# The gate projection of a streaming encoder layer, moved from the input stage to the samples' attention

## What was changed

`project` makes only keys, values and queries, 18 blocks. Beside keys and values VectorE computes h = x * gain * rms in place, and SP stores it to `h_scratch`. In `window_prompt` SP loads h back, in tiles, over the heads of kT and v_tok that are no longer read (`load_x`), after the first weight block of z has been split by GpSimd in `diff_prompt`. The caches now go in quarters of 1 MB (`unit`) through a ring of five; a quarter's place is loaded again when the matmuls that read it are done (`k_used`, `v_used`). `Band` only takes over tables that `Ahead` held.

In the samples' stage h is split into x_hi and x_lo run by run (ScalarE; VectorE and GpSimd). The z product of one block is three units of 24 matmuls, one for each run of 384 tokens, with two PSUM banks in turn, and TensorE runs three units in each sample. A unit's result goes through ScalarE's sigmoid, VectorE's product, and GpSimd's multiplication into qo; the samples' 128 columns of z are kept in SBUF for the merge. Weights have one w_raw, loaded by ScalarE's queue. turn(i) and average(i) now follow scores(i) in the same sample; `prob` and `turned` are single, `post` shares a bank with `mixed`.

```diff
 NQ = 8
-NB_IN = NZ + 2 * NKV + NQ
-G_KV = NZ // 2
-G_Q = G_KV + NKV
+NB_IN = 2 * NKV + NQ
 G_IN = NB_IN // 2
...
+            plane = attention.enter_context(nc.sbuf_tensor("plane", [P, 2 * KT * TOK], F32))
+            split = nc.alloc_sbuf_tensor_at("split", [P, 2 * KT * TOK], F32R, offset=at)
+            kT = plane[:, 0:5 * TOK].rearrange("p (b t) -> p b t", b=5)
+            v_tok = plane[:, 5 * TOK:10 * TOK].rearrange("p (t c) -> p t c", t=TT)
+            upper = plane[:, 10 * TOK:]
+            x_raw, _ = gate_operands(plane)
+            x_lo, x_hi = gate_operands(split)
+            diff_q = DiffQ(nc, attention, early, lam_in, tables)
+            project(nc, xT, w_in, gains, tables, h_dram, vnew_dram, kT_out, vT_out,
+                    ka_cache, va_cache, rolled_k, rolled_v, qo, kT, v_tok, upper, consts, gain, w_slot, diff_q)
+            ahead = Ahead(nc, attention, x_raw, diff_q.neg_lam, sinks, tables, kb_cache, vb_cache,
...
+        merge(nc, w_slot, early, xT, pT, w_out, w_gate, w_ple, yT, qo, ident, ones, g_sub, g_post, g_ple)
+
+
+def gate_operands(plane):
+
+
+    def tiles(first):
+        return plane[:, first:first + TOK].rearrange("p (t c) -> p t c", c=P)
+
+    values = plane[:, 5 * TOK:10 * TOK].rearrange("p (t c) -> p t c", t=TT)
+    early = [tiles((1 + k) * TOK) for k in range(4)] + [values[:, :, (1 + k) * P:(2 + k) * P] for k in range(4)]
+    late = [tiles(0), values[:, :, 0:P]] + [tiles((10 + k) * TOK) for k in range(6)]
+    return early, late
...
+            for j in range(NB_IN):
+                r = j % 2
+                wait(sp, w_lo_done, j - 1)
+                sp.dma_start(w_raw[r], w_in[NZ + j]).then_inc(w_in_sem[r], 16)
...
+                k = j - 5
+                if 0 <= k < KT:
+                    sp.wait_ge(h_done, k + 1)
+                    sp.dma_start(h_dram[k], x_raw[:, k, :]).then_inc(h_stored, 16)
...
+                k = j - 1
+                if 0 <= k < KT:
+                    dve.wait_ge(added, KT // 2 + 1)
+                    dve.scalar_tensor_tensor(out=x_raw[:, k, :], in0=x_raw[:, k, :], scalar=g_pre[:, k:k + 1],
+                                             in1=rms, op0=ALU.mult, op1=ALU.mult).then_inc(h_done, 1)
...
+                dve.wait_ge(h_stored, 16 * KT)
...
+        self.ring = mk.sb("ring", [P, self.UNITS * BH * 512])
...
+    def load_unit(self, sp, u):
+
+        item, part = divmod(u, self.PER_ITEM)
+        half = part % 2
+        if part < 2:
+            source = self.caches[0][item][:, :, half * 512:(half + 1) * 512]
+        else:
+            source = self.caches[2][item][:, half * 4:(half + 1) * 4, :]
+        sp.dma_start(self.unit(u), source).then_inc(self.unit_in[u % self.UNITS], 16)
...
+    def load_x(self, sp):
+        for k in range(KT):
+            sp.dma_start(self.x_raw[k], self.h_dram[k].rearrange("p (t c) -> p t c", c=P)).then_inc(self.x_in, 16)
...
+    def split_first(self, pool):
+        raw, hi, lo = self.w_slot
+        pool.wait_ge(self.w_arrived, 16)
+        pool.tensor_copy(hi[:], raw[:]).then_inc(self.first_split, 1)
+        pool.wait_ge(self.first_split, 1)
+        pool.tensor_tensor(lo[:], raw[:], hi[:].bitcast(F32), ALU.subtract).then_inc(self.first_split, 1)
...
+            ahead.load_weight(sp, 0)
...
+            ahead.keep_new_keys(pool, kT)
+            ahead.split_first(pool)
...
-            sp.wait_ge(ahead.own_zeroed, 2)
+            sp.wait_ge(ahead.kept, 3)
+            ahead.load_weight(sp, 1)
             for item in range(2):
...
+                ahead.load_small_keys(sp, item)
+                ahead.load_small_values(sp, item)
+            for unit in range(ahead.UNITS):
+                ahead.load_unit(sp, unit)
+            ahead.load_x(sp)
...
+            for u in range(ahead.UNITS, ahead.PER_ITEM * DEC):
+                item, part = divmod(u, ahead.PER_ITEM)
+                if part == 0 and item >= 2:
+                    sp.wait_ge(scored, item - 1)
+                    ahead.load_small_keys(sp, item)
+                    sp.wait_ge(av_done, item - 1)
+                    ahead.load_small_values(sp, item)
+                last_item, last_part = divmod(u - ahead.UNITS, ahead.PER_ITEM)
+                if last_part < 2:
+                    sp.wait_ge(k_used, 2 * last_item + last_part + 1)
+                else:
+                    sp.wait_ge(v_used, 2 * last_item + last_part - 1)
+                ahead.load_unit(sp, u)
...
+            def x_low(n):
+                for k in BY_POOL:
+                    pool.wait_ge(x_hi_done, KT * n + k + 1)
...
+            def low(b):
+                pool.wait_ge(w_hi_done, b)
...
+            def gate(u):
+                b, n = divmod(u, NCH)
+                pool.wait_ge(multiplied, u + 1)
+                first, size = n * RUN, min(RUN, SEQ - n * RUN)
+                pool.tensor_tensor(qo[:, b, first:first + size], qo[:, b, first:first + size],
+                                   swish[u % 2][:, 0:size], ALU.mult).then_inc(gated, 1)
+                if size < RUN:
+                    pool.tensor_copy(z[:, b, :], swish[u % 2][:, size:RUN]).then_inc(gated, 1)
...
+            for i in range(DEC):
+                if i > 0:
+                    gate(NCH * i - 1)
+                low(i + 1)
+                gate(NCH * i)
+                gate(NCH * i + 1)
+                if i + 2 < DEC:
+                    pool.wait_ge(scored, i + 1)
+                    pool.wait_ge(gated, gates_through(NCH * i + 1))
+                    sample_q.place(pool, i + 2, i % 2)
+                    pool.wait_ge(q_ready, PLACES * (i + 3))
+            gate(NU - 1)
...
+            def unit(u):
+                b, n = divmod(u, NCH)
+                if b == 0:
+                    pe.wait_ge(ahead.first_split, 2)
+                elif n == 0:
+                    pe.wait_ge(w_lo_done, b)
+                wait(pe, multiplied, u - 1)
+                out = tiles(acc[:, u % 2, 0:RUN])
+                for k in range(KT):
+                    if b == 0:
+                        pe.wait_ge(x_hi_done, KT * n + k + 1)
+                        if k in BY_POOL:
+                            pe.wait_ge(x_lo_pool, len(BY_POOL) * n + BY_POOL.index(k) + 1)
+                        else:
+                            pe.wait_ge(x_lo_dve, by_dve_before[KT] * n + by_dve_before[k] + 1)
+                    last = three_passes(pe, out, w_hi[b % 2][:, k, :], w_lo[b % 2][:, k, :],
+                                        run_of(x_hi[k], n), run_of(x_lo[k], n),
+                                        start=(k == 0), stop=(k == KT - 1))
+                last.then_inc(product, 1)
...
+            def turn(i, j):
+                if j == 0:
+                    pe.wait_ge(exp_done, 3 * (i + 1))
+                    if i == 0:
+                        pe.wait_ge(padded, 1)
+                    wait(pe, out_dve, i)
+                elif j == 1:
+                    wait(pe, out_act, 2 * i)
+                else:
+                    pe.wait_ge(out_act, 2 * i + 1)
+                for k in range(4 * j, min(4 * j + 4, NB_KEYS + 2)):
+                    last = pe.transpose(blocks[:, j % 2, (k % 4) * P:(k % 4 + 1) * P],
+                                        prob[:, k * P:(k + 1) * P], ident)
+                last.then_inc(block_ready, 1)
...
                 scores(i)
-                if i >= 2:
-                    put(i - 2)
+                unit(NCH * i)
                 if i >= 1:
-                    turn(i - 1)
-                    average(i - 1)
-            turn(DEC - 1)
-            put(DEC - 2)
-            average(DEC - 1)
+                    put(i - 1)
+                unit(NCH * i + 1)
+                turn(i, 0)
+                turn(i, 1)
+                if i < DEC - 1:
+                    unit(NCH * i + 2)
+                turn(i, 2)
+                average(i)
+            unit(NU - 1)
...
+            def multiply(u):
+                dve.wait_ge(sigmoid, u + 1)
+                dve.tensor_tensor(swish[u % 2][:], acc[:, u % 2, 0:RUN], swish[u % 2][:], ALU.mult).then_inc(multiplied, 1)
...
+            dve.wait_ge(ahead.x_in, 16 * KT)
+            x_low(0)
             for i in range(DEC):
-                if i >= 2:
-                    take(i - 2)
+                if i >= 1:
+                    take(i - 1)
                 bias(i)
-                if i >= 1:
-                    clear(i - 1)
+                if i == 0:
+                    x_low(1)
                 factors(i)
-            take(DEC - 2)
-            clear(DEC - 1)
+                if i == 0:
+                    x_low(2)
+                multiply(NCH * i)
+                multiply(NCH * i + 1)
+                clear(i)
+                if i < DEC - 1:
+                    multiply(NCH * i + 2)
             take(DEC - 1)
...
+            def x_high(n):
+                for k in range(KT):
+                    act.activation(run_of(x_hi[k], n), run_of(x_raw[k], n), ACT.Copy).then_inc(x_hi_done, 1)
...
```

(34 more changed lines are left out.)

511 lines of the change are left out of this document (251 added, 260 removed).

## What the kernel has to compute

```
h = RMSNorm_pre(x)
[qA|kA|vA|zA|qB|kB|vB|zB] = h @ w_in
oA = attention over a window of 128 (+ own chunk), with sinks and ALiBi
oB = RMSNorm(A1 v - lambda A2 v): two softmax maps per head, over all keys
mix = concat(oA * silu(zA), oB * silu(zB)) @ w_out
x = x + RMSNorm_post(mix)
y = x + sigmoid(x @ w_gate) * RMSNorm_ple(p @ w_ple)
```

## The kernel as it stood

| | |
|---|---|
| profiled execution | 938.84 us |
| its span, first to last instruction | 937.0 us |
| mean granted TensorE clock | 0.946 |
| TensorE, VectorE, ScalarE, GpSimd busy | 88%, 42%, 32%, 24% |
| moved by DMA | 92.54 MB, mean 99 GB/s |
| project / diff / window / sample / merge start | 0 / 364.9 / 476.9 / 553.1 / 669.6 us |

### Its profile

One profiled execution on the slowest core, in us unless ns is written; L12 is line 12 of the kernel. 1 busy time (PEld: TensorE's weight loads), 2 busy tenths in 40 slices (PEclk: granted clock), 3 DMA queues, 4 the chain that ended last, 5 costly groups with the idle time before them and its releaser, 6 DMA issues. The chain is left out here.

```text
span 937.0 us, 13184 instructions
## 1 busy us (share of the span) xinstructions
PE 821.5 (88%) x5207; PEld 727.6 (78%) x5207; DVE 389.2 (42%) x901; ACT 301.3 (32%) x622; POOL 222.3 (24%) x149
## 2 busy tenths in 40 slices
PE   4799999999999997988877775665799999889998
PEld 3799999999999996665555444443699996488998
DVE  6831001110111103898859642312432435985743
ACT  6221120111110002777759642212421112552111
POOL 6353342221222110000025341121312210742220
PEclk9999999999999998999979897867799999899999
DMA  7022222212211201000063036868281100020311
GB/s 303 23 96 96 95 96 71 96 73 95 95 53 41 99 0 42 5 1 1 1 229 147 1 119 247 347 267 324 69 320 45 45 23 0 23 68 26 135 57 76
DMA packets 29606, 92.54 MB, mean 99 GB/s; under 512 B 4457, under 2 KB 10089, under 8 KB 28393
## 3 DMA queue, kind: packets, MB, share of 16 engines
q1 hardware_dynamic: 26960, 81.18, 23.8%
q10 hardware_dynamic: 2592, 10.62, 2.8%
HBM read 76.13 MB, written 16.58 MB: 99 GB/s over the span
## 5 line engine op out<-in xcount | busy, mean ns | idle before, releaser
L216 PE MATMUL in_acc<-in_x_hi,w_hi 128*128 128x384 f32 x312 | 107.4, 344 | 19.2 <-DVE in_x_lo L444 18.6
L217 PE MATMUL in_acc<-in_x_lo,w_hi 128*128 128x384 f32 x312 | 106.6, 342 | 0.0
L218 PE MATMUL in_acc<-in_x_hi,w_lo 128*128 128x384 f32 x312 | 106.5, 341 | 0.0
L216 PE MATMUL in_acc<-in_x_hi,in_w_hi 128*128 128x384 f32 x312 | 105.0, 336 | 0.0
L218 PE MATMUL in_acc<-in_x_hi,in_w_lo 128*128 128x384 f32 x312 | 104.3, 334 | 0.0
L217 PE MATMUL in_acc<-in_x_lo,in_w_hi 128*128 128x384 f32 x312 | 104.2, 334 | 0.0
L216 PEld LDWEIGHTS in_acc<-in_x_hi,w_hi 128*128 128x128 f32 x312 | 59.3, 190 | 21.4 <-issue 18.6
L216 PE MATMUL mrg_acc<-mrg_a_hi,w_hi 128*128 128x384 f32 x192 | 67.0, 349 | 6.1 <-issue 3.0
L217 PE MATMUL mrg_acc<-mrg_a_lo,w_hi 128*128 128x384 f32 x192 | 65.5, 341 | 0.0
L218 PE MATMUL mrg_acc<-mrg_a_hi,w_lo 128*128 128x384 f32 x192 | 65.4, 340 | 0.0
L216 PE MATMUL mrg_acc<-mrg_a_hi,mrg_w_hi 128*128 128x384 f32 x192 | 64.2, 334 | 0.0
(11 more groups left out here) (226 smaller groups left out, 1591.5 us busy)
## 6 DMA issues: line engine op xcount, KB each, us to landing
qo<-xT SPq DMA_DIRECT2D x16, 576.0 KB, 9.1
kT<-kb_cache SPq DMA_DIRECT2D x4, 2048.0 KB, 9.2
v_tok<-vb_cache SPq DMA_DIRECT2D x4, 2048.0 KB, 7.7
arena<-kb_cache SPq DMA_DIRECT2D x4, 2048.0 KB, 11.4
arena<-vb_cache SPq DMA_DIRECT2D x4, 2048.0 KB, 7.8
w_raw<-w_in SPq DMA_DIRECT2D x13, 512.0 KB, 3.4
in_w_raw<-w_in SPq DMA_DIRECT2D x13, 512.0 KB, 3.5
z_scratch<-in_squares ACTq DMA_DIRECT2D x8, 576.0 KB, 2.8
```

The costliest lines, as they stand in the source:

```text
L216: pe.matmul(out, w_hi, x_hi, start=start, stop=False)
L217: pe.matmul(out, w_hi, x_lo, start=False, stop=False)
L218: return pe.matmul(out, w_lo, x_hi, start=False, stop=stop)
```

## Timing with the edit

New time over old: 0.944, so faster.

The changed kernel takes **886.68 us** (median of four runs, 884.02 to 887.77), the kernel before 939.37 us (four runs). The ratio is 0.944, with a 95% interval of 0.941 to 0.947. The forecast was 891 us in a range of 882 to 908. The profiled execution took 887.77 us, with a span of 885.6 us.

The account below looks back on a forecast made before the run. TensorE bounded the first stage, a relay of transfers the samples' stage. From 938.84 us, -100.5 + 51.0 + 1 = -48.5 gave 890.3; with 0.5 for the median, 891 us, range 882 to 908.

Parts of the forecast that it names:

- First stage: Project stage: eight blocks of 72 matmuls leave at 12.56 us each, 100.5 us removed; products and stores of h cost nothing.
- The bound of the samples' stage: Samples' stage: TensorE's own work, 154.9 us, becomes the bound; 19.4 us a sample, stage 167.5 us, 51.0 more.
- The bound of 17 us for the pieces: Gate units: a moving operand in three pieces of 128 columns costs between nothing and 17 us; taken as 0.
- 6 us for hand-offs: Samples' stage: TensorE's hand-offs between unlike steps, eight a sample, cost 0 to 6 us; taken as 0.
- Sample 0: First sample: TensorE waits for splits of x, 26.2 in place of 19.4 us, 6.9 more, plus 2 for low clock.
- Diff stage: First prompt stage: GpSimd's key copy and weight split slow VectorE's two-operand steps by 0 to 3 us; taken as 1.
- Merge: Last stage: keeps its work, z comes from SBUF, cold start of up to 2.6 us left as it is; no change.
- The chain (1): Samples' stage: small steps through ScalarE end last in every sample, 1 to 3 us each, 898 to 914 us; chance 0.15.
- The tables (2): ScalarE: each function table change costs twice what its load shows, 0.6 us a sample, 895 us; chance 0.07.
- The caches (3): Samples' stage: cache transfers stay the bound, deciding below 198 GB/s; 907 us at 180 GB/s; chance 0.04.
- The clock (4): Samples' stage: clock does not rise; 36 us more at 0.81, 925 us; chance 0.04 of lower mean, 0.02 of slower than before.
- rival 5: Larger gain: the merge starts at full clock and sample 0 costs half, 884 us; chance 0.10.

Follow-up runs that it names:

- e5: Changed kernel with every gate unit's 24 matmuls issued twice, the output the same: 977.81 us.
- e9: Changed kernel with ScalarE copying each of the eight later weight blocks to w_hi three times in place of once: 886.46 us.
- e10: Changed kernel with ScalarE copying each of the eight later weight blocks to w_hi seven times in place of once: 900.38 us.
- e6: Changed kernel with a ring of four cache quarters in place of five: 885.61 us, ratio to before 0.946.
- e1: Changed kernel with another order of ScalarE's and VectorE's splits, sigmoid and product in sample 0 alone: 881.85 us, ratio 0.939.
- e4: Changed kernel with each of the 24 gate units issuing one of its 24 matmuls, all else kept: 862.26 us.
- e7: Changed kernel with a ring of three cache quarters in place of five: 919.49 us.
- e8: Changed kernel with the exponential in place of the sigmoid in the gate units, so no function table changes in the samples' stage: 888.56 us, ratio 0.946.

## Review

### Why the prediction was right

**First stage, -100.5 us.** A block's period on VectorE's rows was the right unit of account, and eight products and stores of h cost nothing, as argued: VectorE empties the third block of keys and values at 66.39 us in place of 166.63, 100.2 us sooner. That the stage agrees to the tenth is luck, since the first matmul behind it comes at 262.7 to 264.8 us in the kernels with this code.

**The bound of the samples' stage.** Right in kind and within 1.6 us in size. The sum of TensorE's own work was the right sum: the period is 19.3 us for 19.4, a doubled unit costs its 4.17 us (e5), the chain has 5.5 us of room (e9, e10), and the ring has more than it needs (e6). For ScalarE I had given copies at 12.9 us of the sample; 495.4 less 482.5 is 12.9. The moving operand in three pieces is at full pace, 0.17 us from matmul to matmul. From a unit's first matmul to the end of its last interval it is 4.25 to 4.28 us, a little over my mark of 4.2, because the first interval is 0.25 us long; shorter steps elsewhere make up for it. The bound of 17 us for the pieces was far too wide, and so was that of 6 us for hand-offs.

**Sample 0.** 27.57 us against 28.2 forecast; five other profiles with the same order of steps have 26.0 to 26.2. The kind of wait was right, splits ahead of the first product, but the path was not, and that the size came out is in part luck. I had one wait of 4 to 6 us before the third unit, behind ScalarE's copies, table load and sigmoid (done at 18.3 us, product to 19.0). TensorE waits twice: 2.95 us before the second unit for its x_lo, which I hadn't seen, and 2.87 us before the third. ScalarE's copies go faster than I had said, 0.41 us each, and its sigmoid is done at 17.0; what holds the product until 18.8 are VectorE's six subtractions. Only the changed kernel's profile has 1.4 us at the lower level that nothing covers, for my 2. What I also did not see is that the order of these steps was free to be chosen: ScalarE stood 3.6 us before its exponent, room for eight of the copies (e1).

**Diff stage, the term that was mis-sized.** I had taken 1 us in a bound of 0 to 3, by slowing VectorE's wide steps for the time of GpSimd's. It was 2.7 us, 1.9 by the split and 0.7 by a spell of the clock. The step that failed is the thought that a meeting costs a share of its duration: a step of 0.16 us lasted 1.85 us, and what waited behind it lost as much. The price is what is left of GpSimd's instruction, whatever the size of VectorE's.

**Merge.** 0 forecast, -2.4 found, of which 1.7 us are one spell of the lower clock in the profile of before. The difference of the medians, 52.7 us, was 4.2 us above my sum of 48.5: 1.6 us of that are the samples' stage, 2.4 the merge, 0.7 the window, less 1.8 of the diff stage; that makes 2.9, the span's 51.4 less 48.5, and the last 1.3 us lie between single executions and medians.

**The rivals.** The chain (1) is 5.5 us a sample away from deciding. The tables (2) cost 1.28 us a load and reach TensorE in no sample; in sample 0 too VectorE's subtractions end after the sigmoid. The caches (3) decide when a quarter is freed 3 us too late. The clock (4) stayed at 0.99, since TensorE has no gap in a later sample; e4 and e7 show what stood behind the rival: a mean of 0.72 where the units are gone, and 1.7 us a sample behind a wait of 3 us. The gain came out 4.3 us larger than forecast, more than half of the way to rival 5's 884, though not by its means: the merge did start at the lower level, and sample 0 cost nearly what was said.

Open is why the low-clock spells fall differently from one kernel to the next with the same code around them (the merge, 264.2 to 266.1 us; the unchanged sample 0, 23.2 to 24.9).

### What to carry to other kernels

Work moved out of a stage that TensorE fills, into one where it idles, is free there until its idle time is used up, and from then on costs its full time; here 100.5 us left one stage and added 49.4 us to the other. So sum up TensorE's own steps in the receiving stage and ask what would make it wait. Here it also kept the clock up for the steps that were there. An idle GpSimd is not a free one: before a subtraction is put on it, look which steps of VectorE with two operands in SBUF lie on the path in those 2.4 us, and put it where there are none. Where a stage begins with work that later rounds don't have, write its order out for each engine and look for the places where one stands. And before a step is shortened, look whether its result is waited for: the table load was not on the path, and without it sample 0 became longer.

### What the hardware showed that I had not expected

- A VectorE step of 128x2 waited out a GpSimd subtraction of 128x1024: 1.85 us for 0.16. A step of 128x512 took 2.46 us for 0.68. Steps with one operand in PSUM or with a single operand, as the biases and the reciprocal before it (0.28 and 0.16 us while GpSimd worked), were not held up.
- Taking a load of 1.28 us off ScalarE lengthened TensorE's wait for the next unit from 2.9 to 4.4 us, through two other engines (e8).
- Removing 95.8 us of matmuls gave 25 us. Most of that is the chain of small steps beneath; but what was left of TensorE's work ran at the lower clock level, at 3.64 us for what had taken 1.96.
